# Root and copies of a chunk moved to later slots in two projections of a transformer kernel

**Profiler page.** One profiled execution on the slowest core, in us unless ns is written; L12 is line 12 of the kernel. 1 busy time (PEld: TensorE's weight loads), 2 busy tenths in 40 slices (PEclk: granted clock), 3 DMA queues, 4 the chain that ended last, 5 costly groups with the idle time before them and its releaser, 6 DMA issues. The chain is left out here.

```text
span 2334.4 us, 41513 instructions
## 1 busy us (share of the span) xinstructions
PE 2035.0 (87%) x16568; PEld 1813.8 (78%) x16568; DVE 1646.4 (71%) x2761; ACT 964.9 (41%) x1503; POOL 101.4 (4%) x92
## 2 busy tenths in 40 slices
PE   8975799988579997988787878999778999999996
PEld 4873589968379985878777768999656778999996
DVE  3747788857779777773565753899996777666665
ACT  2514443335543334332444634445563334444442
POOL 1000000000000003410000200000000000000000
PEclk9967999999889998996998979999999999999998
DMA  7583488833157863320000134776005666555553
GB/s 267 207 199 111 160 307 321 295 128 127 43 220 291 305 219 113 105 91 3 2 5 3 56 116 147 226 228 214 10 0 194 218 216 228 182 194 183 189 190 135
DMA packets 163176, 376.42 MB, mean 161 GB/s; under 512 B 12586, under 2 KB 107562, under 8 KB 150954
## 3 DMA queue, kind: packets, MB, share of 16 engines
q1 hardware_dynamic: 153778, 365.50, 45.5%
q10 hardware_dynamic: 9218, 8.40, 1.0%
HBM read 362.85 MB, written 11.01 MB: 160 GB/s over the span
## 5 line engine op out<-in xcount | busy, mean ns | idle before, releaser
L1386 DVE TENSOR_TENSOR experts_v_lo<-experts_v,experts_v_hi 128x1024 fp32r<-128x1024 f32 x128 | 156.8, 1225 | 96.3 <-ACT experts_v_hi L1360 95.7
L1360 ACT CAST experts_v_hi<-experts_v 128x1024 fp32r<-128x1024 f32 x128 | 134.3, 1050 | 217.8 <-DMA experts_v<-in_peer_v 113.5
L1334 PE MATMUL experts_py<-experts_v_hi,experts_c_hi 128*128 128x512 f32 x512 | 204.0, 398 | 16.6 <-DVE experts_v_lo L1386 15.5
L1567 PE MATMUL ffn_pa<-all_h_hi,ffn_u_hi 128*128 128x256 f32 x704 | 198.6, 282 | 6.1 <-DVE ffn_u_lo L1628 6.1
L1335 PE MATMUL experts_py<-experts_v_lo,experts_c_hi 128*128 128x512 f32 x512 | 201.5, 394 | 0.0
L1569 PE MATMUL ffn_pa<-all_h_hi,ffn_u_lo 128*128 128x256 f32 x704 | 198.1, 281 | 0.0
L1568 PE MATMUL ffn_pa<-all_h_lo,ffn_u_hi 128*128 128x256 f32 x704 | 198.1, 281 | 0.0
L1338 PE MATMUL experts_py<-experts_v_hi,experts_c_lo 128*128 128x512 f32 x512 | 158.5, 391 | 0.0
L2981 PE MATMUL route_pa<-all_h_hi,route_u_hi 128*128 128x256 f32 x512 | 146.5, 286 | 8.9 <-DVE route_u_lo L2866 8.9
L1320 PE MATMUL experts_pa<-all_h_hi,experts_u_hi 128*128 128x256 f32 x512 | 144.7, 283 | 1.4 <-DVE experts_u_lo L1381 1.4
L2982 PE MATMUL route_pa<-all_h_lo,route_u_hi 128*128 128x256 f32 x512 | 145.8, 285 | 0.0
(11 more groups left out here) (582 smaller groups left out, 5762.0 us busy)
## 6 DMA issues: line engine op xcount, KB each, us to landing
experts_v<-in_peer_v SPq DMA_DIRECT2D x128, 512.0 KB, 3.4
ffnw_u<-in_ffn_columns SPq DMA_DIRECT2D x44, 1024.0 KB, 7.8
ffn_ada_w<-in_ada_w SPq DMA_DIRECT2D x40, 1024.0 KB, 5.4
route_u<-in_peer_u SPq DMA_DIRECT2D x64, 512.0 KB, 3.9
experts_u<-in_peer_u SPq DMA_DIRECT2D x64, 512.0 KB, 4.4
ffnw_v<-in_ffn_rows SPq DMA_DIRECT2D x44, 512.0 KB, 9.0
l1w_w<-in_diff_w_in SPq DMA_DIRECT2D x12, 1024.0 KB, 5.0
main_mod<-in_dn_w_qkv SPq DMA_DIRECT2D x24, 512.0 KB, 3.2
```

What stands on the lines that cost most here:

```text
L1334: pe.matmul(py[:, 2 * t + n, :], c_hi[:, b, part], v_hi[:, b, cols], start=start, stop=False)
L1386: dve.tensor_tensor(v_lo[:, i % 2, :], v[:, i % 2, :], v_hi[:, i % 2, :].bitcast(F32), ALU.subtract).then_inc(v_split, 1)
L1567: pe.matmul(out, u_hi[:, b, cols], h_hi[:, c, :], start=(c == 0), stop=False)
```

**Old kernel.**

- time, median of 3 runs: 2335.53 us (2329.22 to 2338.27)
- the profiled execution: its time, its span: 2336.21 us, 2334.4 us
- TensorE busy in the span: 2035.0 us (87%)
- VectorE busy: 1646.4 us (71%)
- ScalarE busy: 964.9 us (41%)
- first projection: about 46 to 125 us of the span
- second projection: about 500 to 581 us of the span

**Reference program.**

```python
def rms_norm(t, gain):
    y = tf * lax.rsqrt(jnp.mean(tf * tf, axis=-1, keepdims=True) + NORM_EPS)
    return (y * gain).astype(t.dtype)

def qk_prep(t, gain, cos, sin):
    return partial_rope(rms_norm(t, gain), cos, sin)

# sparse layer (h @ w_in has 2840 columns, heads of 64)
mq, mk, mv, nq, nkv, ng = jnp.split(h @ w_in, SPARSE_SPLITS, axis=-1)
# differential layer (3072 columns; q and k are normed, v isn't)
q, k, v = jnp.split(h @ w_in, [qk_w, 2 * qk_w], axis=-1)
```

**Modification.** The table of sums has four entries in place of two. In slot j ScalarE now takes the root of chunk j - 2 (before: j - 1) and copies chunk j - 3 (before: j - 2); VectorE takes the factor of chunk j - 2 (before: j - 1) and rotates the group that ends with chunk j - 3 (before: j - 2). The last normed chunk has its root, factor, copies and rotation all in one slot, j - 2 == final.

```diff
-        most = max(heads)
+        most, final = max(heads), len(heads) - 1
...
-        ss = st.sb("ss", [P, 2, TT, most])
+        ss = st.sb("ss", [P, 4, TT, most])
...
             def mean(j):
                 n = heads[j]
                 dve.wait_ge(squared, j + 1)
-                if j >= 2:
-                    dve.wait_ge(placed, j - 1)
-                s = ss[:, j % 2, :, 0:n]
+                if j >= 4:
+                    dve.wait_ge(placed, j - 3)
+                s = ss[:, j % 4, :, 0:n]
...
                 if 1 <= j <= len(heads):
                     mean(j - 1)
-                if j - 2 in ends:
-                    rotate(j - 2)
-                if 1 <= j <= len(heads):
-                    factor(j - 1)
+                if j - 3 in ends and j - 3 != final:
+                    rotate(j - 3)
+                if 0 <= j - 2 <= final:
+                    factor(j - 2)
+                if j - 2 == final:
+                    rotate(final)
                 if len(heads) <= j < len(chunks):
...
                 if 1 <= j <= len(heads):
                     square(j - 1)
-                if 2 <= j <= len(heads) + 1:
-                    place(j - 2)
-                if 1 <= j <= len(heads):
-                    root(j - 1)
+                if 0 <= j - 3 < final:
+                    place(j - 3)
+                if 0 <= j - 2 <= final:
+                    root(j - 2)
+                if j - 2 == final:
+                    place(final)
```

More of the change, by code:

```diff
@@ L858, in factor @@
             def factor(j):
-                s = ss[:, j % 2, :, 0:heads[j]]
+                s = ss[:, j % 4, :, 0:heads[j]]
                 dve.wait_ge(root_ready, j + 1)
@@ L930, in place @@
                         last = act.activation(z[:, t, col + h * HEAD:col + (h + 1) * HEAD], in_banks(j)[:, t, cols],
-                                              ACT.Copy, scale=ss[:, j % 2, t, h:h + 1])
+                                              ACT.Copy, scale=ss[:, j % 4, t, h:h + 1])
                 kept = heads[j] * HEAD
```

**Forecast.** The prediction took TensorE to pace the middle of both projections, leaving only the tails to cost: 2335.5 + 4.1 (second projection) + 3.9 (first) = 2343.5 us, with a range of 2338 to 2350.

**Outcome.** The edit hardly moved the run time (+0.25%).

| | before | after |
|---|---|---|
| median of 17 runs each, taken side by side | 2339.92 us (2329.22 to 2343.54) | 2344.01 us (2340.93 to 2352.12) |
| ratio, 95% interval | | 1.0025 (1.0017 to 1.0033) |
| profiled execution: time, span | 2336.21, 2334.4 us | 2344.01, 2342.2 us |
| TensorE / VectorE / ScalarE busy | 2035.0 / 1646.4 / 964.9 us | 2039.7 / 1646.1 / 963.7 us |

The kernel became slower by a quarter of a per cent; 0.0025 of 2339.92 is 5.8 us (4.0 to 7.7). The medians of both kernels lie above the median of the three runs known at first, 2335.53 us. No engine has more work: VectorE and ScalarE are busy as long as before, and TensorE does the same 16568 matmuls at a mean granted clock of 0.929 in place of 0.934.

What follows compares the result with a forecast made beforehand.

Steps and rivals of the forecast that it cites:

- No gain and no loss in the middle: Middle of both projections: TensorE busy throughout at full granted clock, so removed waits return nothing and no new wait is expected.
- the removed waits of ScalarE and VectorE: Middle of both projections: ScalarE's wait for the mean and VectorE's for the root lie beside TensorE's work, returning nothing.
- the copies still land before the banks are needed: Middle of both projections: a chunk's copies, a slot later, still land before TensorE needs the banks again; no new wait.
- Second projection: forecast +4.1 us: End of the second projection: TensorE waits for the later last split and the stage ends behind it, +4.1 us.
- a rotation of 2.7 us ahead of a fold: Second projection, VectorE's slot 8: it gains a rotation of 2.7 us ahead of its folds.
- what the shift frees: Second projection, slots before slot 8: time freed there, so the split at 559.68 moves only to about 562.
- the last chunk's factor and the wait for its copies: Second projection, slot 9: factor comes after the split, VectorE waits 1.75 us for copies; 1.9 us of the last split's delay.
- First projection: forecast +3.9 us: End of the first projection: VectorE's last fold, ending at 125.07 us, moves by about 3.9 us and the stage with it.
- the same two terms: First projection: slot 9 gains a rotation, about +2.3 us, and slot 10 the wait for the copies, about +1.7 us.
- the stage ends with VectorE's last fold; TensorE's small last chunk is not what ends it: End of the first projection: VectorE's last fold, at 125.07 us before the change, sets the stage's end.
- the forecast's picture: First projection with the old slots: VectorE's last fold ends the stage, so its delay of about 3.9 us counts in full.
- The strongest way to a worse time: Both projections: later copies free the banks some 0.5 us late in about 12 slots, with the tails 2350 us; slower: chance 0.24.

**Why the prediction was right, and its cost too large.**

**The cause.** The kernel takes 1.0025 times as long (1.0017 to 1.0033, some 5.8 us) because the last normed chunks of both projections have their rotation, factor and copies a slot later, in slots in which VectorE, which takes its work in the order of the loop, also folds modulation pieces (2.34 us each) and still owes TensorE the last splits or the stage its last fold. With only the last four normed chunks of each projection put back into the old slots, and all others left a slot late, the ratio was 0.9999 (0.9990 to 1.0008), and both projections were as short as before.

**"No gain and no loss in the middle" was right.** The prediction said that TensorE paces the middle, that the removed waits of ScalarE and VectorE lie beside it, and that the copies still land before the banks are needed. In the middle of both projections of the kernel after TensorE is busy 15.00 of 15.00 us at full granted clock, and the run with only the tails put back shows no cost of the rest.

**Second projection: forecast +4.1 us, measured +3.2.** The forecast put a rotation of 2.7 us ahead of a fold, less what the shift frees (2.3), plus 1.9 us for the last chunk's factor and the wait for its copies, so 4.2 us for the last split. The split moved by 4.26 us (2.24 and 2.02). What was mis-sized is what follows: the forecast let the end follow the split one to one. Before, TensorE's clock was at half rate for much of the last chunk, which took 8.7 us at a mean clock of 0.66. After, TensorE idled longer before the chunk ahead of it (3.66 us in place of 1.43), and that chunk ran at 0.65 behind VectorE's folds, where it cost nothing. Before the last chunk it then idled 3.10 us in place of 3.83, and that chunk took 7.6 us at 0.78. So 1.1 us came back. The rows show this course; no run shows what sets for how many matmuls the clock stays low. This is stable: the stage took 83.64 and 83.63 us in two traces with the new slots, and 80.46, 80.34 and 80.34 in three with the old ones at its end.

**First projection: forecast +3.9 us, measured about +2.4.** The forecast let the last fold move by the same two terms, 3.9 us in all, and the stage end with it. The fold did move by 3.9 us in the profiled executions (4.3 counted from the stage's first cast). The step that failed is "the stage ends with VectorE's last fold; TensorE's small last chunk is not what ends it". Before, the fold ended at 125.07 us and TensorE's last chunk at 126.58. That chunk has 24 columns in place of 256, yet its 48 matmuls start 0.11 us apart, and from 123.67 on 0.21 us apart at half the clock. VectorE's copy of this chunk at 122.63 us is no sign of its end; it takes only the first of the two token tiles. So the first 1.5 us of the fold's delay were covered in this trace. How much is covered hangs on TensorE's clock in that chunk: with the old end TensorE finished 2.7 us after the fold where the clock fell early, and only 0.2 us after it in three traces where the clock stayed full until the last matmul or to the end. There the forecast's picture was nearly right. With the old slots the stage took 80.3 to 83.1 us in four traces, 81.2 on average, with the new ones 83.4 and 83.9. With the change in the first projection alone the ratio was 1.0015 (1.0003 to 1.0027), in the second alone 1.0016 (1.0004 to 1.0028).

**The sum.** 3.2 + 2.4 = 5.6 us by the traces against 5.8 by the ratio; the forecast had 8.0, 0.34%, beyond the interval's end of 0.33% by little. That the forecast time of 2343.5 us lies 0.5 us from the measured median of 2344.01 is luck: the forecast cost is 3.9 us above the difference of the two medians (4.1 us), and its base of 2335.5 us, the median of three runs, is 4.4 us below the median of 17. The strongest way to a worse time, copies that free the banks too late, did not occur.

**What else the cost depends on.** In the second projection the cost depends on where the folds stand. With both of them moved behind the last split, the new slots made the stage 1.8 us longer than the old ones (76.39 against 74.57 us) in place of 3.2, and that by the end of the folds, while TensorE waited 0.73 us for its last splits. These lengths come from one trace of each kernel; the ratios, 0.9988 (0.9977 to 0.9999) with the new slots and 0.9997 with the old, don't show the 1.8 us. Moving the folds shortened the stage by 5.9 us with the old slots, but the whole kernel took 0.9997 times as long (0.9988 to 1.0007). Some 4 us were lost again behind the stage: 1.3 in its transpositions, at a granted clock of 0.76 after 3.2 us of idling, 1.1 in a wait for a transfer that was as long in two kernels with the folds in their old slots, and the rest is not explained.

**What to carry to other kernels.**

When work is moved a slot later in an in-order loop, the middle tells nothing once another engine paces it: go to the last slots and ask what stands behind the moved work on its engine. A stage's end belongs to whichever engine is last, so a delay of another one costs only what exceeds the first one's lead; look up both ends before the delay is put into the sum. Where two profiled spans differ by a few us, compare the stages' lengths from a common start: here a stretch that nothing touched varied by 4.3 us.

**What the runs showed of the hardware that was not expected.**

- Matmuls with 24 moving columns start 0.11 us apart, those with 256 columns 0.12 us apart, both at full granted clock and with a new load of 128 weight columns each. The narrow chunk saves little: 5.4 us for its 48 matmuls against 6.0 for those with 256 columns. The Trainium skill, "TensorE: Matmul & The Clock Gate", section "LDWEIGHTS (loading the stationary operand)", says that the load of weights takes their columns over 1.2 in ns, whatever the rows; for 128 columns that would be an estimate of 107 ns, which agrees with the 0.11 us at full clock, but not with the 0.21 us between the same matmuls at half the clock. The table in "Back-to-back issue gap" of the same page gives some 25 ns for isolated matmuls of up to 64 columns; this trace does not show that, since every matmul has its own load, and the page says itself that small ones are under-counted then.
- TensorE's granted clock fell while it issued these 24-column matmuls without a gap: at 123.67 us in the kernel before, 123.03 in the one with the folds late, 123.93 after, only at the last matmul in two others, and not at all in two. The matmuls then start 0.21 us apart. The narrow chunk took 5.4 us where the clock stayed (the change in the second projection alone, with the folds late) and 8.0 us where it fell first (the old slots with the folds late).
- Chunks of 256 columns in front of which TensorE had idled 3.10, 3.66 and 3.83 us ran at half rate for a part of their matmuls, and one after 1.43 us did not: the same 48 matmuls took 7.6 us at a mean clock of 0.78, 8.9 at 0.65 and 8.7 at 0.66, against 6.0 at 1.00. After 3.10 us of idling the first nine matmuls still ran at full rate, after 3.66 and 3.83 us none did.
